# A weight stream stored partition by partition instead of transfer by transfer

### What is the reference?

```python
cond = silu(c)                                        # (1, 2048)
mod = cond @ w_ada + b_ada                            # w_ada (2048, 12288)
shift1, scale1, gate1, shift2, scale2, gate2 = split(mod, 6)
h = modulate(rms_norm(x, norm1_g), shift1, scale1)
z = h @ w_in                                          # w_in (2048, 6400): q, k, v, pool, two gates
...                                                   # banded attention y_attn, causal pooling y_pool
merged = gate_attn * (y_attn @ w_branch_attn) + gate_pool * (y_pool @ w_branch_pool)
x = x + gate1 * (merged @ w_out)
h2 = modulate(rms_norm(x, norm2_g), shift2, scale2)
q = h2 @ w_query                                      # 8 heads, product keys, top 16 of 16384 experts
u = expert_down[idx]                                  # rows of 2048, chosen by the data
act = gelu(einsum('td,thkd->thk', h2, u)) * softmax(top)
x = x + gate2 * einsum('thk,thkd->td', act, expert_up[idx])
```

### Which lines change?

The host stores the stream with the partition as its slowest dimension. The 128 rows of a transfer, 16 KB each, lay one behind the other in memory, 2 MB in one piece; now a partition's rows of all 97 transfers lie one behind the other, and the rows of one transfer lie 97 times 16 KB, 1.59 MB, apart. The transfer takes the same elements to the same slots, in the same order.

```diff
                         if n >= RING:
                             sp.wait_ge(tile_used, n - RING + 2)
-                        sp.dma_start(slot_pair[n % RING // 2][:, :], stream[n // 2])\
+                        sp.dma_start(slot_pair[n % RING // 2][:, :], stream[:, n // 2, :])\
                           .then_inc(pair_landed[n % RING // 2], 16)
...
-    stream = np.ascontiguousarray(stream.reshape(N_TILES // 2, 2, P, TILE).transpose(0, 2, 1, 3)
-                                  .reshape(N_TILES // 2, P, 2 * TILE))
+    stream = np.ascontiguousarray(stream.reshape(N_TILES // 2, 2, P, TILE).transpose(2, 0, 1, 3)
+                                  .reshape(P, N_TILES // 2, 2 * TILE))
```

### Where does the old version spend its time?

One profiled execution on the slowest core, in us unless ns is written; L12 is line 12 of the kernel. 1 busy time (PEld: TensorE's weight loads), 2 busy tenths in 40 slices (PEclk: granted clock), 3 DMA queues, 4 the chain that ended last, 5 costly groups with the idle time before them and its releaser, 6 DMA issues.

```text
span 836.1 us, 5768 instructions; the slowest of 8 cores (820.7 to 836.1 us)
## 1 busy us (share of the span) xinstructions
PE 575.9 (69%) x2328; PEld 195.4 (23%) x2328; DVE 230.2 (28%) x409; ACT 61.9 (7%) x155; POOL 127.3 (15%) x132
## 2 busy tenths in 40 slices
PE   2866678897877667767666876777755547767565
PEld 0311233343422212122112221222211112222221
DVE  1000010111000000000010000127838677779854
ACT  0200010011000000000000000101001100111100
POOL 0000000000000000000000000001316465667530
PEclk9899899999998999999988899999887789899779
DMA  9999999999999999999999999999999999998993
GB/s 282 338 337 334 345 341 345 342 346 331 342 345 346 344 344 342 342 346 335 347 340 347 345 343 343 348 342 339 342 332 332 327 304 296 313 323 284 338 322 133
DMA packets 33450, 275.20 MB, mean 329 GB/s; under 512 B 11905, under 2 KB 12161, under 8 KB 12425
## 3 DMA queue, kind: packets, MB, share of 16 engines
q1 hardware_dynamic: 14992, 207.63, 72.7%
q0 software_dynamic: 18432, 67.21, 24.5%
HBM read 341.32 MB, written 0.52 MB: 409 GB/s over the span
## 4 chain that ended last, share of the span: by engine, by line
DMA 78%; PE 12%; issue 7%; DVE 2%; POOL 1%; SPq 0%; ACT 0%; POOLq 0%; DVEq 0%
DMA slot_pair<-stream 60%; PE bank L391 7%; DMA home_keys<-down,expert 4%; DMA slot_pair<-up,up_rows 4%; DMA slot_pair<-down,expert 4%; PE bank L466 3%; DMA home_xn<-down,expert 3%; DMA home_query<-down,expert 3%; PE bank L652 1%; DVE products_b L1048 1%; DVE dots L1048 0%; PE h_rows L641 0%; POOL slot_pair L374 0%; POOL home_keys L360 0%; DVE x L1073 0%
## 5 line engine op out<-in xcount | busy, mean ns | idle before, releaser
L391 PE MATMUL bank<-slot_pair,cond_rep 128*64 128x512 f32 x768 | 208.7, 692 | 106.9 <-DMA slot_pair<-stream 106.9
L652 PE MATMUL bank<-slot_pair,diag 128*64 128x512 f32 x480 | 125.0, 678 | 74.8 <-DMA slot_pair<-up,up_rows 74.7
L391 PE MATMUL bank<-slot_pair,h_t 128*64 128x512 f32 x448 | 114.7, 662 | 37.6 <-DMA slot_pair<-stream 36.4
L391 PEld LDWEIGHTS bank<-slot_pair,cond_rep 128*64 128x64 f32 x768 | 59.0, 156 | 249.5 <-issue 129.9
L360 POOL DMA_INDIRECT home_xr<-down,expert x6 | 6.1, 1012 | 580.8 <-DVE expert L1022 577.7
L652 PEld LDWEIGHTS bank<-slot_pair,diag 128*64 128x64 f32 x480 | 42.2, 156 | 157.3 <-issue 152.3
L374 POOL DMA_INDIRECT slot_pair<-up,up_rows x64 | 63.2, 988 | 82.3 <-PE bank L652 44.8
L391 PEld LDWEIGHTS bank<-slot_pair,h_t 128*64 128x64 f32 x448 | 34.0, 150 | 113.6 <-issue 69.1
L831 DVE TENSOR_TENSOR small<-h_rows,vec 128x8 f32<-128x8 f32 x8 | 1.0, 165 | 170.4 <-PE h_rows L410 170.4
L391 PE MATMUL bank<-slot_pair,m_t 128*64 128x512 f32 x128 | 32.6, 657 | 13.9 <-DMA slot_pair<-stream 13.2
L466 PE MATMUL bank<-slot_pair,h_t 128*128 128x512 f32 x64 | 27.7, 594 | 2.6 <-DMA slot_pair<-stream 2.6
(11 more groups left out here) (179 smaller groups left out, 352.4 us busy)
## 6 DMA issues: line engine op xcount, KB each, us to landing
slot_pair<-stream SPq DMA_DIRECT2D x97, 2048.0 KB, 32.9
xr<-x_rows SPq DMA_DIRECT2D x1, 1024.0 KB, 13.7
pool_wt<-pool_w SPq DMA_DIRECT2D x1, 1024.0 KB, 36.2
keys<-keys_t SPq DMA_DIRECT2D x1, 1024.0 KB, 33.6
slot_pair<-up,up_rows POOLq DMA_INDIRECT x64, 17.3
vec<-vec_in SPq DMA_DIRECT2D x1, 488.5 KB, 3.8
slot_pair<-down,expert POOLq DMA_INDIRECT x22, 23.0
out<-x SPq DMA_DIRECT2D x1, 256.0 KB, 2.0
```

What stands on the lines that cost most here:

```text
L391: mm = pe.matmul(bank[b][h * T:(h + 1) * T, :], lhs(cc), w[:, c, h, :], start=(cc == 0 and not opened), stop=(cc == 2 * count - 1))
L652: mm = pe.matmul(bank[g][h * T:(h + 1) * T, :], lhs, rows[:, h * BANK:(h + 1) * BANK], start=first, stop=last)
```

### What were the times without the change?

| | before |
|---|---|
| time, median of 3 runs | 834.92 us (834.57 to 836.4) |
| time of the profiled execution | 837.88 us |
| span of the profiled core, the slowest of 8 | 836.1 us (the cores: 820.7 to 836.1) |
| TensorE matmul busy | 575.9 us, 69% of the span |
| VectorE busy | 230.2 us, 28% |
| moved by the core's 16 DMA engines | 275.20 MB, mean 329 GB/s |
| of it by the queue of SyncE, which holds the stream | 207.63 MB, 72.7% of the engines' time |
| of it by the queue of the gathers | 67.21 MB, 24.5% |

### What was predicted before the run?

The prediction took the kernel to be bound by its transfers while the stream runs; 835 us plus 3 us for a 0.5% slower stream, with the tail unchanged, gave 838 us, range 831 to 852.

### What happened to the run time?

New time over old: 0.9963, so close to no change.

The changed kernel takes 832.61 us (median of 14 runs, 830.93 to 835.33) where the kernel before, run in turn with it on the same chip, takes 834.93 us (14 runs, 832.75 to 839.1). The ratio is 0.9963, 95% interval 0.9948 to 0.9978: a gain of 0.4%, 2.3 us between the medians. The two profiled executions lie further apart than the medians, 837.88 and 833.08 us; the profiled execution of before was one of its slower ones, 2.95 us above its median.

What follows compares the result with a forecast made beforehand.

Steps and rivals of the forecast that it cites:

- the sum: Whole kernel: 835 us before plus 3 us for the slower stream, tail unchanged, gives 838 us.
- The stream is bound by its transfers, and TensorE waits.: Stream, 200 to 600 us: DMA engines always busy at 342 to 344 GB/s, TensorE working only 142 of 200 us.
- No byte, transfer, wait or instruction is removed; only the order in which the memory is touched can cost or gain.: Stream's queue: packets stay runs of 16 KB; one transfer's packets lie 1.59 MB apart, so only memory order matters.
- The order costs 0.5%, scaled down from the gathers of 8 KB rows, which run 3% below the stream.: Stream: runs twice the gathers' length and evenly spread, so an estimated 0.5% loss, 340.3 GB/s, 3 us more.
- The gathers bound the cost at 3%, 18 us.: Gathers, 640 to 680 us: 332 GB/s for a full share, 3% below the stream; that loss would be 18 us.
- Any change of the rate goes one for one into the time.: Stream: a change of its reading rate passes fully into kernel time, and everything behind the stream shifts with it.
- The rival: Stream: spreading rows by 1.59 MB avoids engines and cores meeting in memory; 346 GB/s, 7 us less, 828 us; faster 0.2.

### Why was the prediction wrong?

The prediction said 838 us, 3 us slower, by a loss of 0.5% in the rate of the stream. The kernel became 0.4% faster: 832.61 against 834.93 us, ratio 0.9963 (0.9948 to 0.9978). The range of 831 to 852 us held that time only by its width; the sum went the other way.

The main cause: with its rows placed elsewhere in memory, the stream's packets got shorter, with the same packets, bytes and number of instructions. In the profiled executions the mean 16 KB packet fell from 764.8 to 758.4 ns, and the 1% longest began at 1337 ns and not at 1493; the mean last issue of the eight cores came at 577.5 us and not at 583.6. Those two executions differ by 4.8 us, as that of the kernel before was a slow one; the 2.3 us between the medians correspond to about 3 ns of the mean packet, an estimate from 12,416 packets on 16 engines. Only the places of the rows in memory, and with them the distance in each transfer's source, differ between the two kernels. That these places can set the rate was shown on another chip by the same layout with another distance: with the rows 128 times 16 KB (2.10 MB) apart and not 97 times, the same number of instructions took 1559.87 us where the kernel before took 848.1, with packets of 1630 ns. With the rows 32 KB apart the kernel was 0.4% slower there (ratio 1.0038, 1.0021 to 1.0055). What in the memory the rows meet at, no run shows. Nor was anything else tried on the chip of the gain, so whether the distance of 97 times 16 KB, any gap, or the place that the array itself got in memory made the 0.4% isn't told apart.

Point by point:

- "The stream is bound by its transfers, and TensorE waits." Right: the 16 DMA engines were busy 0.99 to 1.00 of the stream before and after, at 342 to 344 GB/s. The Trainium skill's "HBM Reference", section "Specifications (TRN2)", puts a core's share at about 358 GB/s when both cores of a pair stream; the trace agrees, with 4% below it. That left little room for a gain.
- "No byte, transfer, wait or instruction is removed; only the order in which the memory is touched can cost or gain." Right: 14,992 packets and 207.63 MB on that queue before and after.
- "The order costs 0.5%, scaled down from the gathers of 8 KB rows, which run 3% below the stream." This step failed, in its sign: in place of a cost of 3 us the new order gained 2.3 us between the medians, and in the profiled executions the mean packet was 0.8% shorter. The step from 3% to 0.5% had no measurement behind it, and the gathers mix small packets and skipped rows into their rate, so they didn't price distance by itself.
- "The gathers bound the cost at 3%, 18 us." This failed as well, though the change itself didn't reach it: on another chip rows 2.10 MB apart cost 712 us (1559.87 less 848.1). Places that the data chose say little about places at one fixed distance.
- "Any change of the rate goes one for one into the time." Right as far as one profiled execution of each can show: the shorter packets are worth 5.0 us, the mean last issue came 6.2 us earlier, and the time fell 4.8 us (837.88 to 833.08). The mean span of the cores fell 4.1 us (831.3 to 827.2), less than the stream: between the first gather and the last landing of one, 239.5 us became 240.9, with the same work; two profiles of the unchanged kernel on another chip differ there by 2.5 us (241.6 and 239.1), so this may be scatter.
- The rival, that rows end to end meet in the same parts of the memory, named the right direction; it put the rate at 346 GB/s and the gain at 7 us. The mean packets of the profiled executions, 16 engines times 16,384 bytes over 764.8 and 758.4 ns, are 342.8 and 345.7 GB/s, worth 5.0 us of the stream; the medians gained 2.3. Whether the rows do meet in the same parts of the memory, as it said, isn't shown.

How far the result reaches: on another chip, where the kernel before takes about 848 us, the same change took 847.19 us, ratio 1.0004 (0.9988 to 1.0019): no gain. Its packets were 0.5% shorter in one profile (771.8 against 775.6 ns), but the profiled execution of the kernel before, 850.04 us, was longer than any of its 16 timed runs, and 3.8 ns are worth 2.9 of the 3.15 us by which the two profiled executions differ. A distance of 101 times 16 KB gave nothing there (1.0001, packets as before), and one of 112 times gave packets of 769.4 ns and 845.16 us in a single run, within the 843.84 to 849.08 us of the kernel before. So the placement of the rows is what was changed and what gained, but the 0.4% belongs to that layout on that chip. Why the other chip doesn't gain stays open.

### What carries over to other kernels?

In this kernel the DMA engines were busy all the time of the stream while packets of one size took from 608 ns to beyond 1493, and the distance between the rows that are read together could change the time by a factor of 1.8: it is a quantity to choose. Five of the six distances tried (2, 3, 97, 101 and 112 times 16 KB) came within half a per cent of rows end to end, and the one gain that was clear of the scatter on one chip was gone on another, so such a gain has to be timed again there before it is kept. A distance of 128 times 16 KB (2.10 MB) cut the rate to less than half. A mean packet duration from one profiled execution moves with the time of that execution; compare that time with the median before reading a difference of some ns. Price a regular distance by a run with that distance, not by random gathers.

### What was not expected of the hardware?

- Rows 128 times 16 KB apart: 157 GB/s and packets of 1630 ns, with the engines at a busy share of 0.98 to 0.99; rows 112 times 16 KB apart, also a multiple of 16 times 16 KB, 340 GB/s.
- Each transfer one piece of 2 MB again, but with its rows permuted and read with one more dimension in the access: 217 GB/s on the same 16 engines, with 97.5% of the packets at 998 ns or more and a spread of only some 80 ns in the middle half, around twice the shortest packet of the other layouts. This limit looks different from that of the rows 128 times 16 KB apart and is unexplained.
- The chips differ: the kernel before takes 834.93 us on one and about 848 on another. In profiled executions of 837.88 and 850.37 us its mean packet is 764.8 and 775.5 ns, 1.4% apart, which is worth 8.3 of those 12.5 us.
